# Merge, routing and experts in one block: a tile's norm, transposes and logits between w_out's products, logits transposed, item 0's weights loaded early

**Profiler page.** How to read it: one execution, slowest core, us unless ns; L and a number is a source line. 1 busy time by engine, 2 the same in 40 slices (tenths; PEclk the granted TensorE clock), 3 DMA queues, 4 the chain that set the end, 5 groups by cost and what they waited for, 6 DMA issues and landing times. The chain is left out here.

```text
span 1678.4 us, 21775 instructions
## 1 busy us (share of the span) xinstructions
PE 1604.2 (96%) x8298; PEld 727.3 (43%) x8298; DVE 522.3 (31%) x1223; ACT 283.6 (17%) x649; POOL 58.5 (3%) x129
## 2 busy tenths in 40 slices
PE   8899999999988998899999999999999999999996
PEld 5456555666845663533333333333333333333332
DVE  4511333344355213223132222322223132221324
ACT  2301312234244200001011010110101001010111
POOL 5400000000000000000000000000000000000000
PEclk9999999899999999599999999999999999999998
DMA  9932545161733740789999999999999999999995
GB/s 343 380 115 81 174 136 105 51 247 65 231 82 104 160 139 12 311 335 419 416 420 418 417 419 417 418 418 417 419 416 418 419 416 419 417 418 419 415 419 219
DMA packets 138792, 506.16 MB, mean 302 GB/s; under 512 B 17926, under 2 KB 56186, under 8 KB 104888
## 3 DMA queue, kind: packets, MB, share of 16 engines
q1 hardware_dynamic: 134610, 481.73, 74.1%
q0 software_dynamic: 4080, 23.73, 3.7%
q10 hardware_dynamic: 54, 0.05, 0.0%
HBM read 498.32 MB, written 28.06 MB: 314 GB/s over the span
## 5 line engine op out<-in xcount | busy, mean ns | idle before, releaser
L2117 PE MATMUL bank<-wring,ex_xe 128*64 128x512 f32 x2048 | 455.5, 597 | 0.0
L2193 DVE TENSOR_TENSOR acc<-acc,bank 128x512 f32<-128x512 f32 (+1 forms) x198 | 121.1, 678 | 505.2 <-PE bank L2094 505.2
L2117 PEld LDWEIGHTS bank<-wring,ex_xe 128*64 128x64 f32 x2048 | 141.5, 137 | 308.6 <-issue 306.4
L2142 PE MATMUL bank<-wring,ex_atT 128*64 128x512 f32 x1024 | 226.8, 595 | 0.0
L2142 PEld LDWEIGHTS bank<-wring,ex_atT 128*64 128x64 f32 x1024 | 70.7, 137 | 133.3 <-issue 127.9
L2164 ACT ACTIVATE ex_oht<-bank 128x320 f32<-128x320 f32 x32 | 14.0, 438 | 574.8 <-PE bank L2126 574.8
L2079 PE MATMUL bank<-xn,ex_oh 128*64 128x512 f32 (+1 forms) x396 | 99.8, 622 | 2.8 <-DVE ex_oh L2182 2.8
L2094 PE MATMUL bank<-ex_ys,ex_oht 64*128 64x512 f32 x396 | 93.9, 606 | 0.8 <-ACT ex_ys L2151 0.8
L952 PE MATMUL bank<-uT,w_slots 128*128 128x320 f32 x256 | 80.6, 463 | 1.2 <-ACT zf L1085 1.2
L2216 DVE TENSOR_SCALAR ex_gt<-bank 128x512 f32<-128x512 f32 x32 | 22.1, 691 | 162.8 <-PE bank L2117 162.8
L1721 PE MATMUL bank<-zf,w_branch 128*128 128x320 f32 x256 | 69.1, 433 | 0.9 <-PEq L1277 0.9
(11 more groups left out here) (492 smaller groups left out, 1504.7 us busy)
## 6 DMA issues: line engine op xcount, KB each, us to landing
wring<-w_gu SPq DMA_DIRECT2D x128, 2048.0 KB, 18.0
wring<-w_dn SPq DMA_DIRECT2D x64, 2048.0 KB, 16.7
w_slots<-w_in SPq DMA_DIRECT2D x11, 2048.0 KB, 9.1
kv_linear<-cache_kv POOLq DMA_DIRECT2D x64, 256.0 KB, 5.3
kv_stage<-kv_linear SPq DMA_DIRECT2D x16, 1024.0 KB, 9.1
w_slots<-w_in SPq DMA_DIRECT2D x4, 1024.0 KB, 8.0
new_C_s<-state_ce POOLq DMA_DIRECT2D x4, 1024.0 KB, 5.2
sa_winkv<-cache_win_kv SPq DMA_DIRECT2D x8, 512.0 KB, 6.4
```

Of the source, the lines that this page charges most:

```text
L2117: last = pe.matmul(half(2 + gu, h), xe[:, k % 4, k // 4, :], m.wring[:, k // 2, o:o + H], start=False, stop=(k == KD - 1))
L2142: last = pe.matmul(half(4, h), atT[:, k % 4, k // 4, :], m.wring[:, 4 + k // 4, o:o + H], start=(k == 0), stop=(k == 7))
L2193: dve.tensor_tensor(part, part, m.bank[SCATTER_BANKS[r]][0:n, :], ALU.add).then_inc(s_acc, 1)
```

**Starting point.**

| of the profiled execution | |
|---|---|
| span | 1678.4 us |
| TensorE (PE) busy | 1604.2 us, 96% |
| VectorE (DVE) busy | 522.3 us, 31% |
| ScalarE (ACT) busy | 283.6 us, 17% |
| granted TensorE clock, mean | 0.974 |
| w_out's products (L1730, L1737) | 27.7 + 7.1 us busy |
| gate and up products in the loop (L2117) | 455.5 us busy, 2048 records |
| down products in the loop (L2142) | 226.8 us busy, 1024 records |

**Computes.**

```python
def merge(z, h_m, h_n, w_bm, w_bn, w_out):
    g = sigmoid(z[..., OFF_BG:N_IN])
    return (g[..., :D] * (h_m @ w_bm) + g[..., D:] * (h_n @ w_bn)) @ w_out

x = x + merge(z, h_m, h_n, w_bm, w_bn, w_out)
xn = rmsnorm(x, n2)
logits = xn @ w_router + b_router            # 32 experts
top_v, top_e = top_k(logits, 4);  top_w = softmax(top_v)
# every chosen expert: [1024 -> 2 x 1024], clipped SwiGLU, [1024 -> 1024]
x = x + sum over the 4 of top_w * (((up + 1) * gate * sigmoid(1.702 * gate)) @ w_dn + b_dn)
y = rmsnorm(x, normf_g)
```

**Patch.** The four blocks become one (`tail`). The third tile of 64 rows is kept as 128 partitions of 512 columns, so the rows are five parts of 128 x 512. TensorE puts tile t's transposes and logits between later products of w_out; the transposes take x before its norm, the norm's gain is multiplied into w_router and the root is applied to the logits. The logits are formed transposed, in four column groups, and a product with a fourfold identity adds the groups and turns them back. Each tile chooses its experts by itself. Item 0's rows are gathered and transposed as the ranks come, before the tables are complete. Item 0's weights are loaded into the slots that the branch weights and w_out leave. In the loop the last tile's scatter is one bank and one addition instead of two; at the end each part is squared as it is added.

```diff
-        def _(sp):  # route
-            weight_loads(sp, m, a, 0)
+        def _(sp):  # tail
+            for ch in range(NCHUNK):
+                if ch < 4:
+                    sp.wait_ge(s_pe, 2 * ch + 2)
+                else:
+                    sp.wait_ge(s_po, PARTS)
+                load_chunk_of(sp, m, a, 0, ch)
+            sp.wait_ge(s_tab, 1)
+            nw = n_items(sp)
+            with sp.Fori(1, nw) as i:
...
+            def turn(t):
+                pe.wait_ge(s_x, 2 * t + 2 if t < 2 else PARTS)
+                for j in range(2):
+                    n = 4 if t < 2 else 2
+                    for k in range(n):
+                        src = x[:, 2 * t + j, k * 128:(k + 1) * 128] if t < 2 else x[:, 4, (2 * j + k) * 128:(2 * j + k + 1) * 128]
+                        last = pe.transpose(m.bank[1 + j][:, k * 128:(k + 1) * 128], src, m.ident[:, :])
+                    last.then_inc(s_tT, 1)
+            def logits_T(t):
+                pe.wait_ge(s_xea, t + 1)
+                pe.wait_ge(s_xed, t + 1)
+                if t > 0:
+                    pe.wait_ge(s_ple, t)
+                n = TILE_ROWS[t]
+                for k in range(KD):
+                    g = k % 4
+                    rows = xT[:, k, t * 128:(t + 1) * 128] if t < 2 else xT2[:, g, k // 4 * 64:(k // 4 + 1) * 64]
+                    last = pe.matmul(m.bank[3][g * NE:(g + 1) * NE, t * 128:t * 128 + n], wr[:, k, :], rows, start=(k < 4), stop=(k >= 4),
+                                     skip_group_check=True)
+                last.then_inc(s_lt, 1)
+            def logits(t):
+                pe.wait_ge(s_ple, t + 1)
...
+                pe.matmul(m.bank[4 + t % 2][:, t * NE:(t + 1) * NE], pl[:, t, :], i4[:, :], start=True, stop=True).then_inc(s_lg, 1)
...
             for t in range(2):
                 for h in range(2):
                     for k in range(KD):
-                        last = pe.matmul(m.bank[4 + n][:, :], mT[:, k, t * 128:(t + 1) * 128],
-                                         wo[:, k, h * 512:(h + 1) * 512], start=(k == 0), stop=(k == KD - 1))
+                        last = pe.matmul(m.bank[4 + 2 * t + h][:, :], mT[:, k, t * 128:(t + 1) * 128], w_out(k, h),
+                                         start=(k == 0), stop=(k == KD - 1))
+                        if (t, h, k) == (1, 1, 3):
+                            logits_T(0)
                     last.then_inc(s_po, 1)
+                    if (t, h) == (1, 0):
+                        turn(0)
             for k in range(KD):
                 for h in range(2):
...
+                if k == 0:
+                    logits(0)
+                if k == 1:
+                    turn(1)
+                if k == 3:
+                    logits_T(1)
+                if k == 4:
+                    logits(1)
+                if k == 6:
+                    pe.wait_ge(s_sel, 2)
+                    ...
+            pe.wait_ge(s_oha, 1)
+            gather(5, 0)
+            turn(2)
+            pe.wait_ge(s_xn, 1)
+            gather(5, 1)
...
+            logits_T(2)
+            logits(2)
+            pe.wait_ge(s_sel, 3)
...
+            gather(5, 2).then_inc(s_gat, 1)
...
+            pe.wait_ge(s_xg, 1)
+            transpose(0, xg, s_xT)
...
+            pe.wait_ge(s_tab, 1)
             nw = n_items(pe)
-            pe.wait_ge(s_oh, 1)
-            gather()
-            pe.wait_ge(s_xg, 1)
-            transpose(0, xg, s_xT)
             with pe.Fori(0, nw) as i:
...
             def scatter(i):
...
                 for t in range(NT):
                     for h in range(2):
-                        pe.matmul(m.bank[SCATTER_BANKS[2 * t + h]][:, :], oht[h * SLOT:(h + 1) * SLOT, t * 128:(t + 1) * 128],
-                                  ys[h * SLOT:(h + 1) * SLOT, :], start=True, stop=True).then_inc(s_sc, 1)
+                        lhs, rhs = oht[h * SLOT:(h + 1) * SLOT, t * 128:t * 128 + TILE_ROWS[t]], ys[h * SLOT:(h + 1) * SLOT, :]
+                        if t < 2:
+                            pe.matmul(m.bank[SCATTER_BANKS[2 * t + h]][:, :], lhs, rhs, start=True, stop=True).then_inc(s_sc, 1)
+                        else:
+                            last = pe.matmul(half(SCATTER_BANKS[4], h), lhs, rhs, start=True, stop=True)
+                last.then_inc(s_sc, 1)
```

More of the change, by code:

```diff
@@ L1671, with branch_view, load_branch_weights @@
 BC = D // 4
-def load_branch_weights(sp, m, a, tile, q):
+PARTS = 2 * (NT - 1) + 1
+H = D // 2
+def branch_view(chunk):
+    return chunk[:, :].rearrange("p (i k n) -> p i k n", i=2, k=KD)
+def load_branch_weights(sp, m, a, q):
+    tile = branch_view(m.ring[q])
     cols = slice(q * BC, (q + 1) * BC)
@@ L1797, in weight_loads @@
[L1797 to L1808, removed]
@@ new lines, in _ @@
+            with sp.Fori(1, nw) as i:
+                e = sp.value_load(etab[0:1, bass.ds(i, 1)], min_val=0, max_val=NE - 1)
+                for ch in range(NCHUNK):
+                    sp.wait_ge(s_used, NCHUNK * i + (ch + 1 - NCHUNK))
+                    load_chunk_of(sp, m, a, e, ch)
+            for n, r in enumerate((0, 1, 2, 3, 4)):
+                sp.wait_ge(s_y, n + 1)
+                if r < 4:
+                    sp.dma_start(y[r], part(r)).then_inc(s_out, 16)
+                else:
+                    for h in range(2):
+                        sp.dma_start(y_s[:, h * H:(h + 1) * H], x[h * 64:(h + 1) * 64, 4, :]).then_inc(s_out, 16)
@@ L2074, in _, with w_out @@
             half = lambda bank, h: m.bank[bank][h * SLOT:(h + 1) * SLOT, :]
-            def gather():
-                for t, n in enumerate(TILE_ROWS):
-                    for h in range(2):
-                        last = pe.matmul(half(0, h), oh[0:n, t, :], m.xn[0:n, t, h * H:(h + 1) * H],
-                                         start=(t == 0), stop=(t == NT - 1))
-                last.then_inc(s_g, 1)
-            def transpose(bank, src, sem):
+            def w_out(k, h):
+                o = k % 4 * D + h * H
+                return m.ring[4 + k // 4][:, o:o + H]
@@ new lines, in logits, with gather @@
+            def logits(t):
+                pe.wait_ge(s_ple, t + 1)
+                if t == 2:
+                    pe.wait_ge(s_lgd, 1)
+                pe.matmul(m.bank[4 + t % 2][:, t * NE:(t + 1) * NE], pl[:, t, :], i4[:, :], start=True, stop=True).then_inc(s_lg, 1)
+            def gather(bank, r):
+                for h in range(2):
+                    if r < 2:
+                        last = pe.matmul(half(bank, h), oh[:, r, :], xn[:, 2 * r + h, :], start=(r == 0), stop=False)
+                    else:
+                        last = pe.matmul(half(bank, h), oh[h * 64:(h + 1) * 64, 2, :], xn[h * 64:(h + 1) * 64, 4, :], start=False, stop=True)
+                return last
@@ L2084, in transpose @@
+            def transpose(bank, src, to):
                 for k in range(4):
                     last = pe.transpose(m.bank[bank][:, k * 128:(k + 1) * 128], src[:, k * 128:(k + 1) * 128], m.ident[:, :])
-                last.then_inc(sem, 1)
+                last.then_inc(to, 1)
+            for f in range(KD):
+                for i, h in enumerate((m.hmT, m.hnT)):
+                    if f % 2 == 0 and i == 0:
+                        pe.wait_ge(m.s_wb[f // 2], 48)
+                    if f >= 2:
+                        pe.wait_ge(s_ev, f - 1)
+                    wb = branch_view(m.ring[f // 2])
+                    for k in range(KD):
+                        last = pe.matmul(m.bank[2 * i + f % 2][:, 0:NTOK], wb[:, i, k, f % 2 * 128:(f % 2 + 1) * 128], h[:, k, :],
+                                         start=(k == 0), stop=(k == KD - 1))
+                last.then_inc(s_pe, 1)
@@ new lines, in _ @@
+            pe.wait_ge(s_wo, 32)
+            pe.wait_ge(s_ev, KD)
+            pe.wait_ge(s_con, 1)
+            for t in range(2):
+                for h in range(2):
+                    for k in range(KD):
+                        last = pe.matmul(m.bank[4 + 2 * t + h][:, :], mT[:, k, t * 128:(t + 1) * 128], w_out(k, h),
+                                         start=(k == 0), stop=(k == KD - 1))
+                        if (t, h, k) == (1, 1, 3):
+                            logits_T(0)
+                    last.then_inc(s_po, 1)
+                    if (t, h) == (1, 0):
+                        turn(0)
@@ new lines, in _ @@
+            for k in range(KD):
+                for h in range(2):
+                    last = pe.matmul(half(0, h), mT[:, k, SEQ:], w_out(k, h), start=(k == 0), stop=(k == KD - 1))
+                if k == KD - 1:
+                    last.then_inc(s_po, 1)
+                if k == 0:
[8 more added lines that the diff above has]
+                    pe.wait_ge(s_sel, 2)
+                    rank = lambda t, lhs, u, first, last: pe.matmul(m.bank[6][:, t * NE:(t + 1) * NE], lhs, sel_b[:, u, :],
+                                                                    start=first, stop=last)
+                    rank(0, tri_b[:, :], 0, True, True)
```

(163 more changed lines are left out.)

687 lines of the change are left out of this document (262 added, 425 removed).

**Forecast.** The loop, set by TensorE's own products at 29.65 us an item, was to keep its pace. A start 18.6 us earlier and about 2 us at the end sum to 20.6 us saved: 1658 us, range 1649 to 1668.

**Outcome.** The kernel now needs 1.1% less time.

The changed kernel took 1660.61 us (median of 4 runs, 1659.11 to 1664.14), the kernel before beside it 1680.62 us; the ratio is 0.989, 95% interval [0.985, 0.993]. The forecast was 1658 us, range 1649 to 1668. The profiled execution took 1659.65 us.

A forecast was written before the change was run, and what follows sets the result against it.

The forecast's parts named there:

- the start 18.6 us earlier: Before the loop: the loop over items starts at 692 instead of 710.6, 18.6 us earlier.
- 7 us for the third tile: After w_out's products: only the third tile's norm, transposes, logits and choice follow, some 7 us, to 677.
- 9 us for counts and tables: After the third tile: counts, weights, owners and tables stay as a chain of small operations, about 9 us, to 686.
- 2 us for reading the item count: After the tables, before the loop: reading the item count takes 2 us.
- 4 us more for waits not seen: Before the loop: 4 us allowed for semaphore waits that the forecast does not see; the loop then starts at 692.
- Work between w_out's products: During w_out: about 6.6 us of transposes, logits, ranks and short waits put between its products, which end near 670.
- mostly waiting: Before the change, between w_out's last product and the loop, 47.4 us: TensorE was said to be mostly waiting.
- Item 0's weights loaded early: Before the loop: the weights have landed by about 702 and are no limit; loading them earlier gives nothing by itself.
- keep its pace: In the loop: it stays at 29.65 us an item, which TensorE's own products of one item add up to.
- loss of pairing: Loop, third tile's scatter and gather: four unpaired products add 0.45 us, twice an item, some 29 us; time about 1687 us.
- The slow first item: Loop's first item, 710.6 to 742.8: stays as it is at 32.2 us.
- The end: From 1662 to the final scaling at 1671.4 and the last store: one barrier and serial squares go, about 2 us.

**Why the prediction was right, and where two of its terms were off.**

- **The main cause: the loop over items starts 23.1 us earlier, because much of the routing no longer stands between w_out's last product and the loop.** That stretch went from 47.4 us to 19.2, while w_out's products end 5.1 us later, with the first two tiles' transposes, logits and choices between them.
- **The forecast put the start 18.6 us earlier, and its pieces met the measured start partly by luck.** It had w_out's products end near 670, then 7 us for the third tile, 9 us for counts and tables and 2 us for reading the item count, which makes 688, and 4 us more for waits not seen, which made 692. Measured were 668.3, 6.9, 10.9 and 1.4 us, and a start at 687.5. Work between w_out's products was put at 6.6 us and cost 5.1; counts and tables took 1.9 us longer than said; the two errors cancel. The forecast also had no term for item 0's gather and its transposes, which now stand among these steps: with the gather and its transposes put behind the tables, the tables' products were done 1.9 us sooner. Nothing answered to the 4 us.
- **Before the change TensorE was not "mostly waiting" in that stretch, as the forecast read it.** It was busy for 35.2 of 47.5 us, from 668 on at a granted clock of 0.50, and while the logits were formed VectorE waited for it. After the change it is busy for 13.7 of 19.2 us. So most of the gain is TensorE's own work that was moved under w_out's products, shortened or run at full clock, and 6.7 us are waits. The forecast's sum did not rest on this reading.
- **What the 23.1 us are made of, by runs that undid one part at a time.** With the first two tiles' transposes, logits and choices put behind w_out's products again the loop started 7.5 us later; with item 0's gather behind the tables 3.6 us later; with the logits formed directly 0.55 us later; with all three undone 14.0 us later. The other 9.1 us were not undone by a run. The traces place 3.6 us of them ahead of the end of the third tile's logits, 1.3 us in its choice, 1.7 us in counts and tables and 2.5 us in the step from the tables to the loop; that the missing barrier, the transposes before the norm and the choice for one tile at a time bring them is argued and not shown.
- **Item 0's weights loaded early were said to give nothing, and gave nothing.** With all six transfers issued only after w_out's products, the first 65 us later, the stretch from w_out's first product to the loop was 59.02 us against 59.06.
- **The step that failed: the loop was to keep its pace of 29.65 us an item.** It runs at 29.79 us and the loop lost 4.1 us, which by luck hid the forecast's error at its start (18.6 us instead of 23.1) almost exactly: the sum, 20.6 us, came out at 20.9 us in the spans and at 20.0 us in the medians. The prediction had seen the danger, products on diagonal quarters of the array, but only as a loss of pairing (products that share the engine two at a time) at 29 us in all. By its own rows that price was half of what it should be: twelve records take 2.85 us, so four that run alone would add some 0.95 us (an estimate) and not 0.45. But the pairs stayed: the four records on quarters take 1.00 us, where four of twelve took 0.93. What costs is the form of the third tile's scatter, 64x64 tiles behind 64x128 tiles: 2.92 us instead of 2.78 us in every item. With the third tile scattered over the full columns again the scatter took 2.78 us and an item 29.64 us. "Changing tiling mode (not just tile) drains the TensorE" (the Trainium skill, TensorEngine Tiling (Array Packing), Key Properties). It gives no price there; the 0.14 us of one more such step an item agree with it. No run separates the step from the pace of the 64x64 products themselves.
- **That step was also incomplete: the loop has two limits close together.** With the faster scatter only 1.8 us came back, because from the 27th of the 32 items on TensorE waited for weights, which arrive at one item in 30.16 us. In the changed kernel the lead that the transfers have at the loop's start lasts to the end. In the kernel before it just did: after the first, items take 29.65 us throughout, and only after 1560 us does the profile list four waits of the weight loads (2.2 us). So in both TensorE sets the pace. Why the lead ran out sooner with the faster scatter than before the change is open.
- **The slow first item was to stay at 32.2 us** and took 31.9 us: it begins at the granted clock of 0.50 in both kernels. With the gather put last, ahead of the loop, it began at full clock, fell to 0.50 from 699 to 702 and took 31.4 us; with the gather last, the logits behind w_out's products and formed directly, the clock was granted in full from about 701 on, ahead of the loop's start at 702.9, and the first item took 29.8 us like the others.
- **The end was to give 2 us, for one barrier and the serial squares,** and gave 1.9 us (14.5 us from the last down product instead of 16.35). With the full scatter and its sixth addition it took 15.3 us, so some 0.8 us of this come from a part that the forecast did not name.
- The transposed logits take 1.06 us a tile against 1.94 us directly. The Trainium skill (TensorEngine Tiling (Array Packing), Performance Considerations) advises swapping the sides and tiling the columns when the moving side has 64 columns or fewer. The trace agrees for the products. On the path the swap was worth 0.55 us for the three tiles as long as the logits stood between w_out's products, where the copy and the product that turns back stand in the chain. Where they stood behind these products, at the lower clock, a tile's direct logits took up to 3.59 us.

**What to carry to other kernels.**

Ask of each small step between two dense stages which engine waits for which: here it paid to move the chain under the first stage's products (7.5 us), and to load weights sooner gave nothing. Shortening the logits gave 0.55 us once they were there; behind w_out's products, at the lower clock, the unshortened logits took 3.59 us a tile and not 1.94. Before calling an engine "mostly waiting", add up its busy time in that stretch. A term for waits that nobody has seen should come from a row or be left out. In a loop where TensorE's time and the transfers' time differ by under 2% (29.64 and 30.16 us), a change of 0.14 us an item shows, and taking it back shows only as long as the other limit's lead lasts.

**What the runs showed of the hardware that had not been expected.**

- The scatter of 12 product records takes 2.78 us when all are on 64x128 tiles and 2.92 us when the last four are on diagonal 64x64 tiles, with the same columns moved; the gather, which had 64x64 tiles after 128x64 ones in both kernels, kept its time (2.87 us).
- The weights' transfers settle at 417 GB/s, 30.16 us an item; they are slower than TensorE at 29.64 us, and with the full scatter no item was longer by it until the 27th.
- With the gather as the last thing before the loop the granted clock was back at 1.00 when the loop began, and the same eight first products took 1.10 us; without it the clock was at 0.50 and they took 1.98 us. The clock fell to 0.50 again for 3 us after a stretch with waits, and the first gate and up products took 8.73 us instead of 7.09.
